# Query and key strips of a stick-breaking attention layer: 512-column products over both input halves, sums on VectorE, and copies placed inside the softplus

**Trace summary.** The page is one execution under the profiler, slowest core; times in us unless marked ns, Lnnn a source line. Parts: engine busy times, 40 slices in busy tenths (PEclk is TensorE's granted clock), DMA queues, the critical chain, the costliest instruction groups (busy, mean ns, idle before and its releaser), DMA issues.

```text
span 1597.2 us, 30962 instructions
## 1 busy us (share of the span) xinstructions
PE 1547.9 (97%) x10555; PEld 1365.1 (85%) x10555; DVE 1193.1 (75%) x2322; ACT 863.6 (54%) x1323; POOL 262.8 (16%) x110
## 2 busy tenths in 40 slices
PE   7889999999999999999999999999999999999998
PEld 7877888888878887898899999988888888878887
DVE  6987888725778887666599853399999999975555
ACT  6755444458754444746456566555554444445543
POOL 2001000155110001100377856600000000000000
PEclk9899999999999999999999999999999999999999
DMA  6125665543466565433545556555555555555564
GB/s 217 62 80 161 195 192 187 184 146 106 137 195 196 186 194 182 130 100 106 172 159 172 171 177 192 185 171 170 171 171 169 172 171 173 174 178 189 192 196 145
DMA packets 72557, 264.67 MB, mean 166 GB/s; under 512 B 8080, under 2 KB 8336, under 8 KB 72112
## 3 DMA queue, kind: packets, MB, share of 16 engines
q1 hardware_dynamic: 71744, 261.00, 50.6%
q10 hardware_dynamic: 752, 2.83, 0.5%
HBM read 262.75 MB, written 1.05 MB: 165 GB/s over the span
## 4 chain that ended last, share of the span: by engine, by line
PE 87%; DVE 4%; ACT 2%; issue 1%; ACTq 0%; DVEq 0%
PE ps L550 17%; PE ps L639 11%; PE ps L640 11%; PE ps L651 10%; PE ps L554 9%; PE ps L538 6%; PE ps L542 6%; PE ps L539 6%; PE ps L1086 2%; PE ps L584 1%; PE ps L592 1%; PE ps L586 1%; DVE arena L1690 1%; DVE hT L1728 1%; DVE w_lo L1690 1%
## 5 line engine op out<-in xcount | busy, mean ns | idle before, releaser
L1177 ACT ACTIVATE w_hi<-ring 128x1024 fp32r<-128x1024 f32 x489 | 515.7, 1057 | 334.0 <-PE ps L651 206.3
L1690 DVE TENSOR_TENSOR w_lo<-ring,w_hi 128x1024 fp32r<-128x1024 f32 x388 | 473.0, 1220 | 97.7 <-ACT w_hi L1177 83.6
L2537 POOL TENSOR_TENSOR w_lo<-ring,w_hi 128x1024 fp32r<-128x1024 f32 x101 | 254.1, 2528 | 759.8 <-DVE w_lo L1690 378.8
L550 PE MATMUL ps<-hT,w_hi 128*128 128x512 f32 x1216 | 308.8, 395 | 3.3 <-DVE hT L1728 2.6
L639 PE MATMUL ps<-w_hi,halves_hi 128*128 128x512 f32 x688 | 271.5, 395 | 2.5 <-DVE w_lo L1690 2.0
L640 PE MATMUL ps<-w_hi,halves_lo 128*128 128x512 f32 x688 | 268.7, 391 | 0.0
L550 PEld LDWEIGHTS ps<-hT,w_hi 128*128 128x128 f32 x1216 | 220.7, 189 | 47.5 <-issue 3.0
L538 PE MATMUL ps<-hT,w_hi 128*128 128x256 f32 x984 | 250.5, 291 | 5.7 <-DVE hT L1728 3.9
L539 PE MATMUL ps<-hT,w_hi 128*128 128x256 f32 x984 | 246.5, 287 | 0.0
L538 PEld LDWEIGHTS ps<-hT,w_hi 128*128 128x128 f32 x984 | 192.3, 195 | 10.3 <-issue 7.6
L539 PEld LDWEIGHTS ps<-hT,w_hi 128*128 128x128 f32 x984 | 192.6, 196 | 0.0
(11 more groups left out here) (301 smaller groups left out, 1590.5 us busy)
## 6 DMA issues: line engine op xcount, KB each, us to landing
ring<-in_strips SPq DMA_DIRECT2D x489, 512.0 KB, 3.5
const<-in_const SPq DMA_DIRECT2D x1, 1352.0 KB, 11.8
x_s<-in_x SPq DMA_DIRECT2D x2, 512.0 KB, 4.6
arena<-in_rel ACTq DMA_DIRECT2D x1, 1024.0 KB, 5.6
arena<-in_keys ACTq DMA_DIRECT2D x1, 1024.0 KB, 7.2
out<-x_s SPq DMA_DIRECT2D x4, 256.0 KB, 2.3
arena<-in_ssm_bc SPq DMA_DIRECT2D x1, 512.0 KB, 6.9
arena<-in_ssm_b SPq DMA_DIRECT2D x1, 512.0 KB, 8.1
```

The costliest lines, as they stand in the source:

```text
L550: pe.matmul(bank, w[0][:, c * P:(c + 1) * P], hT[:, c].rearrange("p s t -> p (s t)"), start=c == 0, stop=False, skip_group_check=True)
L1177: sc.activation(w_hi[:, n % RING, :], ring[:, n % RING, :], ACT.Copy).then_inc(high_ready, 1)
L1690: return ve.tensor_tensor(o, a, b, op)
L2537: po.tensor_tensor(w_lo[:, n % RING, :], ring[:, n % RING, :], w_hi[:, n % RING, :].bitcast(F32), ALU.subtract).then_inc(low_ready, 1)
```

**Old kernel.**

| what | before |
|---|---|
| median of 3 runs | 1596.52 us (1591.95 to 1599.69) |
| profiled execution, its time | 1599.0 us |
| its span | 1597.2 us |
| PE busy | 1547.9 us (97%) |
| DVE busy | 1193.1 us (75%) |
| ACT busy | 863.6 us (54%) |
| mean granted TensorE clock | 0.988 |
| weight loads of line 893 waiting for copies of line 2103, from 330 to 440 us | 6.4 us in 8 waits, longest 3.5 us |
| VectorE's line 2111 (softplus) waiting for ScalarE's Ln, same stretch | 16.3 us in 7 waits |

**Computes.**

```python
def stick_breaking_attention(q, k, v):
    """q,k,v: [B,L,H,d]. A[t,s] = beta_ts * prod_{s<j<t}(1-beta_tj), s<t. Returns [B,L,H*d]."""
...
        z = jnp.einsum('bhqd,bhkd->bhqk', q_blk, kt).astype(jnp.float32) * scale
        mask = kpos[None, :] < qpos[:, None]
        log_keep = jnp.where(mask, jax.nn.log_sigmoid(-z), 0.0)
        log_survive = lax.cumsum(log_keep, axis=3, reverse=True) - log_keep
        weights = jnp.where(mask, jnp.exp(jax.nn.log_sigmoid(z) + log_survive), 0.0)
        return jnp.einsum('bhqk,bhkd->bhqd', weights.astype(vt.dtype), vt)
...
            hn = rmsnorm(x, odd_norm[i])
            q, k, v = jnp.split(hn @ odd_w_in[i], 3, axis=-1)
            mixed = stick_breaking_attention(q, k, v) @ odd_w_out[i]
        x = x + mixed
```

**Modification.** The 16 query and key strips use `strip_wide`. VectorE multiplies both halves of the bank by the scale into `o_wide` (512 columns), waits for that, and adds the two halves into the query or key tile. The order on VectorE changes as well: the copy of query 1 comes ahead of the softplus of pair 0, that of key 1 inside it, and those of query 2 and key 2 inside the softplus of pair 1. From pair 3 on both copies stand, as before, after the softplus of the pair before.

```diff
+        o_wide = Lay(1024)(2, 2, T)
...
                 for j in range(8):
-                    proj_fm(("odd", "q", j))
-                    proj_fm(("odd", "k", j))
+                    for name in "qk":
+                        w = split(AT[("odd", name, j)])
+                        strip_wide(ps[:, proj_bank(), :], w)
...
-                def project(j):
+                def project(j, parts=range(2)):
...
-                        ve.scalar_tensor_tensor(out=dst[:, j, :], in0=ps[:, 4 + m % 2, 0:T],
-                                                scalar=1.0 if n else HD ** -0.5, in1=scale_row, op0=ALU.mult,
-                                                op1=ALU.mult).then_inc(evac, 1)
+                        ve.scalar_tensor_tensor(out=o_wide[:, n], in0=ps[:, 4 + m % 2, :].rearrange(
+                            "p (s t) -> p s t", s=2), scalar=1.0 if n else HD ** -0.5,
+                            in1=bc(scale_row, 1, [P, 2, T]), op0=ALU.mult, op1=ALU.mult).then_inc(proj_wide, 1)
+                        ve.wait_ge(proj_wide, 2 * j + n + 1)
+                        tt(dst[:, j, :], o_wide[:, n, 0, :], o_wide[:, n, 1, :], ALU.add).then_inc(evac, 1)
 
                 def softplus(j):
...
                                             op1=ALU.add).then_inc(sp_ready, 1)
+                    if j < 2:
+                        project(j + 1, [1 - j])
                     ve.wait_ge(sp_ready, j + 1)
...
                     ve.tensor_copy(o_sp_hi, sp).then_inc(sp_high, 1)
+                    if j == 1:
+                        project(2, [1])
...
                 for j in range(8):
-                    project(j)
+                    if j == 0:
+                        project(0)
+                        project(1, [0])
+                    if j > 2:
+                        project(j)
                     if j >= 2:
                         ov_copy(j - 2)
```

More of the change, by code:

```diff
@@ L341, in build @@
         gate_wide = sem("gate_wide")
+        proj_wide = sem("proj_wide")
         up_wide = sem("up_wide")
@@ L2094, in diagonal @@
                     return a.rearrange("p h (b c) -> p h b c", c=P)[:, :, 0:3:2, :]
-                def project(j):
+                def project(j, parts=range(2)):
                     if j == 0:
                         ve.wait_ge(evac, FIRST)
-                    for n, (name, dst) in enumerate((("q", o_qT), ("k", o_kT))):
+                    for n in parts:
+                        name, dst = (("q", o_qT), ("k", o_kT))[n]
                         m = FIRST + 2 * j + n
                         ve.wait_ge(strip_done, AT[("odd", name, j)] + 1)
-                        ve.scalar_tensor_tensor(out=dst[:, j, :], in0=ps[:, 4 + m % 2, 0:T],
-                                                scalar=1.0 if n else HD ** -0.5, in1=scale_row, op0=ALU.mult,
-                                                op1=ALU.mult).then_inc(evac, 1)
+                        ve.scalar_tensor_tensor(out=o_wide[:, n], in0=ps[:, 4 + m % 2, :].rearrange(
[3 more added lines that the diff above has]
+                        tt(dst[:, j, :], o_wide[:, n, 0, :], o_wide[:, n, 1, :], ALU.add).then_inc(evac, 1)
                 def softplus(j):
```

**Outcome.** New time over old: 1.0142, so slower.

The changed kernel takes 1620.01 us (median of 4 runs, 1615.9 to 1621.91) against 1597.34 us before: ratio 1.0142, interval [1.0114, 1.017]. It is slower by 22.7 us, nearly four times the 6.0 us that was forecast (from 1596.5 to 1602.5 us), and the time lies outside the stated range of 1597 to 1608 us.

What follows compares the result with a forecast made beforehand. The prediction took the loop as tied by a full TensorE and by the chain from scores through ScalarE and VectorE. 7.3 - 1.8 = 5.5 us, plus perhaps half a microsecond for the clock, gave 1602.5 us, range 1597 to 1608.

Steps and rivals of the forecast that it cites:

- TensorE gains little from the wide strips: Third layer's head-pair loop: a strip falls from 2.88 to 2.80 us, about 1.3 us over 16 strips, turning into waiting.
- The loop closes through scores, ScalarE, VectorE's softplus and the two copies: Third layer, 8.86 us per head pair: next scores wait for this chain through the other engines, while TensorE is also full.
- Two strips' copies take 2.2 us: VectorE, per head pair: product about 0.69 us, wait 0.03, addition about 0.42; two strips about 2.2 us instead of 0.75.
- Pairs 3 to 7, whose copies still stand between softplus and scores, pay 5 x 1.45 = 7.3 us: Third layer's loop: both copies still stand between softplus and scores in these five pairs, costing 7.3 us more.
- Moving the copies of pairs 1 and 2 gains 1.8 us: Copies move inside the softplus; pair 1's scores start about 1.9 us earlier, pair 2 keeps about that; 1.8 in the sum.
- A lower clock adds half a microsecond: Score products after longer TensorE stalls: a lower clock may add half a microsecond to the time.
- The way to the other side: Loop set by TensorE alone, VectorE's extra work fitting its 1.6 us of waiting: about 1593 us; no separate chance given.

**Why the prediction was wrong.**

The main cause of the loss: the change gives VectorE two additions per head pair with both inputs in SBUF, at a place where GpSimd subtracts weight strips, and such an addition ends only after the GpSimd operation has (at 414.39 us against 414.11 in one pair). It takes 1.9 us instead of 0.42. With GpSimd's subtractions held back until the additions were done, and nothing else changed, the kernel took 1602.3 us instead of 1620.01: 17.7 of the 22.7 us are this overlap. With each copy made of three operations that read at most one input from SBUF, GpSimd's subtractions again beside them, each took 0.42 to 0.43 us, and the kernel 1609.5 us. The Trainium skill, in "SBUF — State Buffer", section "Who interferes with whom", says that a VectorE instruction with two SBUF inputs contends with a GpSimd instruction that reads SBUF, and that the later one waits for the whole of the other; the trace agrees, with 3.04 us for a VectorE operation of 0.96 that began 0.32 us into a GpSimd operation, which takes 2.40 us where nothing meets it.

Point by point, where a pair is the time from one head pair's scores to the next:

- **TensorE gains little from the wide strips: right.** 2.8 to 2.9 us a strip instead of 2.88, lost in waiting in the loop.
- **The loop closes through scores, ScalarE, VectorE's softplus and the two copies, so longer copies lengthen it: right.** A pair took 13.68 us instead of 8.86. The copies' growth is 5.10 - 0.75 = 4.35 us of these 4.82. The rest, 0.48 us, lies between the scores and ScalarE's first operation, 1.46 us against 0.98, where the score products ran slower after TensorE's wait of 3.4 us.
- **Two strips' copies take 2.2 us, from 0.69 us for a product and 0.42 us for an addition: the step that failed.** The product was right (0.68 us); the additions took 1.85 to 1.9 us, and the two copies 5.1. The addition was priced at what such an operation takes with GpSimd idle, and GpSimd does not appear in the prediction. In the kernel before, the softplus's last operation with two SBUF inputs ends about when GpSimd begins, and the two copies that run beside GpSimd read PSUM (two rows of its timeline):

```profile
387.14 0.96 DVE L1690 TENSOR_TENSOR halves_lo<-arena,halves_hi 128x768 fp32r<-128x768 f32 x1
...
387.97 4.73 POOL L2537 TENSOR_TENSOR w_lo<-ring,w_hi 128x1024 fp32r<-128x1024 f32 x2 [4.12 <-ACT w_hi L1177]
```

The change puts two additions into that stretch. With GpSimd held back the copies did take 2.2 us (387.18 to 389.38).
- **Pairs 3 to 7, whose copies still stand between softplus and scores, pay 5 x 1.45 = 7.3 us: right only without the overlap.** From pair 2's to pair 7's scores the kernel before took 44.30 us, the one with GpSimd held back 52.15 (7.85 more), and the changed one 67.34 (23.0 more).
- **Moving the copies of pairs 1 and 2 gains 1.8 us: right for the moves, mostly lost in the change.** Without wide strips the moves alone gave 1593.06 us against 1597.53, of which 1.7 us lie in this stage. In the changed kernel the scores of pair 1 begin 8.22 us after those of pair 0, where it was 10.14, but an addition of pair 2 stands still behind GpSimd for 1.5 us, and at pair 2's scores 0.8 us of the gain is left (20.21 us after pair 0's instead of 21.01). Without the moves the changed kernel took still longer, 1628.4 us.
- **A lower clock adds half a microsecond: too small for the changed kernel.** The granted clock from 350 to 442 us was 0.89 where it was 0.98 before, and in a pair of the changed kernel it costs the 0.48 us above. It goes with the waits: with these cut by holding GpSimd back it was 0.98 again, and one pair took 10.88 us instead of 10.32, so that there the half microsecond was right.
- **The way to the other side, that TensorE alone sets the loop, VectorE's extra work fits into its 1.6 us of waiting, and the time is about 1593 us: it did not come about.** VectorE waits those 1.6 us for ScalarE's result, and the extra work comes behind that result, in the same chain. Even with GpSimd held back a pair grew by 1.46 us, all of the copies' growth.

The predicted 1602.5 us is close to the time of the kernel with GpSimd held back, 1602.3 us, and its terms nearly hold there one by one: five pairs of 1.46 us more (7.3), 0.56 us for the one pair with a lower clock, and 2.3 us gained up to pair 2's scores, where 1.8 was forecast. They add up to the 5.5 us by which this stretch grew; the medians differ by 4.8. The method of summing the chain was sound; what it lacked was a look at what the neighbouring engine does while the new instruction runs.

**What to carry to other kernels.**

Before adding a VectorE operation with both inputs in SBUF, look in the timeline at what GpSimd does at that place; if it reads SBUF there, count VectorE's operation as starting when GpSimd's ends, or take one input from PSUM (1609.5 us here instead of 1620.0), or hold GpSimd's work back (1602.3 us). A duration read from a trace holds only for the neighbours that those instances had, and an operation that stands still shows as busy, so a mean that has doubled without a change of shape is the sign to look for. In a loop that is tied through two engines at once, work added to the chain between them costs its full length: 1.45 us more of copies made a pair 1.46 us longer with GpSimd out of the way.

**What the runs showed that was not expected.**

- An operation that is kept waiting is recorded as running: the addition of 0.42 us is shown as 1.85 to 2.07 us with no idle time before it. VectorE's busy time rose from 1193.1 to 1220.2 us, and by the means of the groups (16 additions of 1204 ns instead of 477, 7 subtractions of 1562 instead of 959) about 16 of these 27 us, by estimate, are the standing still.
- GpSimd seems to wait as well. In the kernel with the moves alone a softplus subtraction met two GpSimd subtractions in a row: it began at 367.30 us and took 1.47 instead of 0.96, and the two took 5.70 us (from 365.33) instead of 4.74, longer by just the 0.96 us of VectorE's operation.
- The kernel before came out free of this overlap within about a tenth of a microsecond (its subtraction is recorded to 388.10 us, GpSimd from 387.97). Moving two copies into a softplus was enough to push its subtraction into GpSimd's: 1.47 us instead of 0.96 with the old strips, 3.10 with the wide ones, where the next pair's took 3.04 as well.
- The granted clock after a wait of TensorE was not the same each time. With the wide strips and no copy moved, the waits ahead of the scores were 0.43 to 7.95 us: after 2.40 and 2.47 us the four score products took 0.71 us at a granted clock of 1.00 (2.4 GHz), after 4.5 us and more 1.23 at 0.50 (1.2 GHz). With GpSimd held back, one pair's scores took 1.08 us at 0.60 after a wait of 1.65 us, and others 0.71 at 1.00 after the same wait.
